# Moving the gated values and the split inputs to other SBUF addresses in a two-block transformer kernel

**Profiler page.** How to read it: one execution, slowest core, us unless ns; L and a number is a source line. 1 busy time by engine, 2 the same in 40 slices (tenths; PEclk the granted TensorE clock), 3 DMA queues, 4 the chain that set the end, 5 groups by cost and what they waited for, 6 DMA issues and landing times. The chain is left out here.

```text
span 2105.1 us, 29266 instructions
## 1 busy us (share of the span) xinstructions
PE 2067.3 (98%) x12240; PEld 1766.4 (84%) x12240; DVE 1364.2 (65%) x2102; ACT 749.5 (36%) x914; POOL 147.8 (7%) x130
## 2 busy tenths in 40 slices
PE   9999999999999999999999999999999999999997
PEld 8979979888888888688888888888888879779997
DVE  5965975876774657547876774655555465666554
ACT  4464464221222543435221222522122252555332
POOL 0400500000002000030000002000000200010001
PEclk9999999999999999999999999999999999999999
DMA  6643654554543310223554543333442334114542
GB/s 236 240 155 134 242 173 161 183 186 171 192 166 121 99 37 9 103 96 113 180 184 173 194 163 117 120 138 113 170 149 89 118 154 140 41 66 154 192 161 90
DMA packets 69227, 301.32 MB, mean 143 GB/s; under 512 B 6128, under 2 KB 24176, under 8 KB 49136
## 3 DMA queue, kind: packets, MB, share of 16 engines
q1 hardware_dynamic: 66384, 290.06, 39.4%
q10 hardware_dynamic: 2720, 9.51, 1.2%
HBM read 298.50 MB, written 1.05 MB: 142 GB/s over the span
## 5 line engine op out<-in xcount | busy, mean ns | idle before, releaser
L413 PE MATMUL PS<-xh,wh 128*128 128x512 f32 (+1 forms) x3708 | 1020.8, 350 | 2.3 <-DVE OA L1503 0.9
L413 PEld LDWEIGHTS PS<-xh,wh 128*128 128x128 f32 x3708 | 671.9, 190 | 93.3 <-issue 1.1
L413 PE MATMUL PS<-xl,wh 128*128 128x512 f32 (+1 forms) x2102 | 718.6, 342 | 0.0
L340 ACT ACTIVATE wh<-raw 128x2048 fp32r<-128x2048 f32 (+3 forms) x225 | 384.7, 1711 | 308.6 <-PE PS L413 229.0
L344 DVE TENSOR_TENSOR wh<-raw,wh 128x2048 fp32r<-128x2048 f32 (+3 forms) x187 | 386.5, 2067 | 120.9 <-ACT wh L340 120.5
L413 PEld LDWEIGHTS PS<-xl,wh 128*128 128x128 f32 x2102 | 400.4, 190 | 44.5
L413 PE MATMUL PS<-HH,wh 128*128 128x512 f32 (+1 forms) x1408 | 396.7, 367 | 0.1
L413 PEld LDWEIGHTS PS<-HH,wh 128*128 128x128 f32 x1408 | 252.7, 188 | 48.8 <-DVE wh L344 0.8
L955 DVE CUSTOM_DVE_ANT_0 NRM<-SQ,CBR 128x1024 f32<-128x1024 f32 x240 | 284.0, 1221 | 5.8
L890 ACT ACTIVATE SI<-PS 128x512 f32<-128x512 f32 (+1 forms) x88 | 48.0, 545 | 590.7 <-PE PS L413 572.7
L413 PE MATMUL PS<-HL,wh 128*128 128x512 f32 (+1 forms) x704 | 258.2, 367 | 0.0
(11 more groups left out here) (381 smaller groups left out, 1989.3 us busy)
## 6 DMA issues: line engine op xcount, KB each, us to landing
raw<-ffi_dram SPq DMA_DIRECT2D x88, 1024.0 KB, 5.0
SQ<-adat_dram SPq DMA_DIRECT2D x120, 512.0 KB, 3.8
raw<-ffo_dram SPq DMA_DIRECT2D x64, 704.0 KB, 4.2
raw<-layer_dram SPq DMA_DIRECT2D x36, 1024.0 KB, 4.9
lent<-layer_dram SPq DMA_DIRECT2D x14, 1024.0 KB, 7.4
raw<-odd_dram SPq DMA_DIRECT2D x12, 1024.0 KB, 4.8
raw<-even_dram SPq DMA_DIRECT2D x9, 1024.0 KB, 4.9
raw<-eout_dram SPq DMA_DIRECT2D x4, 1024.0 KB, 4.9
```

The costliest lines, as they stand in the source:

```text
L340: act.activation(high(i)[:, 0:n], raw[:, i.slot, 0:n], ACT.Copy).then_inc(hi_done, 1)
L413: m = pe.matmul(out, w[rows, o:o + P], x, start=n == 0 and j == 0, stop=n == len(tiles) - 1 and j == 2)
```

**Old kernel.**

| what | value |
|---|---|
| time, median of 3 | 2111.68 us (2107.04 to 2113.06) |
| span of the profiled execution | 2105.1 us |
| PE, matmuls | busy 2067.3 us, 98%, 12,240 |
| PEld, weight loads | busy 1766.4 us, 84% |
| DVE | busy 1364.2 us, 65% |
| ACT | busy 749.5 us, 36% |
| POOL | busy 147.8 us, 7% |
| DMA | 301.32 MB, mean 143 GB/s |
| granted TensorE clock | 9 (90% or more) in all 40 slices |
| longest total wait of PE on one producer | 4.0 us, on NRM at L839 |

**Task.**

```python
D_MODEL, D_FF = 1024, 2816
for l in range(DEPTH):
    xl = post_norm(xl, 0.5 * g1 * swiglu(modulate(xl, sh1, sc1), ffn1_w_in[l], ffn1_w_out[l]))
    xc = post_norm(xc, 0.5 * cg1 * swiglu(modulate(xc, csh1, csc1), ffn1_w_in[l], ffn1_w_out[l]))
    ...
    xl = post_norm(xl, 0.5 * g3 * swiglu(modulate(xl, sh3, sc3), ffn2_w_in[l], ffn2_w_out[l]))
    if not last:
        ...
        xc = post_norm(xc, 0.5 * cg3 * swiglu(modulate(xc, csh3, csc3), ffn2_w_in[l], ffn2_w_out[l]))
```

**Patch.** Only addresses change; no instruction is added, removed or moved. Per partition, as distance from the start of `wh` modulo 512 bytes:

| tile | before | after |
|---|---|---|
| `xh` | 0 | 256 |
| `xl` | 0 | 192 (256 + 448) |
| `HH`, `HL` in stage 0 | 384 | 0 |
| `HH`, `HL` in stage 2 | 384 | 256 |
| `HH`, `HL` in stage 3 | 384 | 64 |
| `HH`, `HL` in stage 5 | 384 | 0 |
| the other buffers at `arena0` | 384 | 64 |

`H_ROOM` is 45 times 512 bytes, so that `HL` has the remainder of `HH`. The steps within `wh` (512 bytes), `xh`, `xl`, `HH` and `HL` (2,048 bytes) are multiples of 512. `X`, `raw`, `rest` and `wh` stay in place; the borrowed homes `lent` and `AM` move with `xh` and `xl`.

```diff
+        H_ROOM = FH * 2 * T * 4 + 512
+        H_AHEAD = {0: 0, 2: 256, 3: 64, 5: 0}
...
+        wh_at = base[0]
         wh = fixed("wh", [P, RING, SLAB], F32R)
         x_at = base[0]
         X = fixed("X", [P, KT, 2 * T])
+        base[0] += 256
+        xh_at = base[0]
         xh = fixed("xh", [P, KT, 2 * T], F32R)
+        base[0] += 448
+        xl_at = base[0]
         xl = fixed("xl", [P, KT, 2 * T], F32R)
+        x_homes = (x_at, xh_at, xl_at)
...
-        ff = phase([("HH", [P, FH, 2 * T], F32R), ("HL", [P, FH, 2 * T], F32R), ("SQ", [P, KT, 2 * T]),
+        ff = phase([("H0", [P, 2 * H_ROOM // 4]), ("SQ", [P, KT, 2 * T]),
                     ("HF", [P, 2, 2 * T]), ("SI", [P, 2, 2 * T]), ("NRM", [P, 4, 2 * T]), ("CBR", [P, 2, D])])
+        hid = {}
+        for m, ahead in H_AHEAD.items():
+            at = arena0 + (wh_at + ahead - arena0) % 512
+            hid[m] = [nc.alloc_sbuf_tensor_at(f"{n}{m}", [P, FH, 2 * T], F32R, offset=at + j * H_ROOM) for j, n in enumerate(("HH", "HL"))]
...
         def pe_ffn(pe, m):
             l, f, j, n = FFN_STAGES[m]
+            HH, HL = hid[m]
...
         def dve_ffn(dve, ch, m):
             l, f, j, n = FFN_STAGES[m]
+            HH, HL = hid[m]
```

More of the change, by code:

```diff
@@ L229, in build @@
         X = fixed("X", [P, KT, 2 * T])
+        base[0] += 256
+        xh_at = base[0]
         xh = fixed("xh", [P, KT, 2 * T], F32R)
+        base[0] += 448
+        xl_at = base[0]
         xl = fixed("xl", [P, KT, 2 * T], F32R)
-        lent = [nc.alloc_sbuf_tensor_at(f"lent{n}", [P, KT, 2 * T], F32, offset=x_at + n * KT * 2 * T * 4)[:, :, T:2 * T]
+        x_homes = (x_at, xh_at, xl_at)
+        lent = [nc.alloc_sbuf_tensor_at(f"lent{n}", [P, KT, 2 * T], F32, offset=x_homes[n])[:, :, T:2 * T]
                 for n in range(LENT_RING)]
-        AM = [nc.alloc_sbuf_tensor_at(f"AM{d}", [P, 4, 2 * T], F32, offset=x_at + (1 + d) * KT * 2 * T * 4) for d in range(2)]
+        AM = [nc.alloc_sbuf_tensor_at(f"AM{d}", [P, 4, 2 * T], F32, offset=x_homes[1 + d]) for d in range(2)]
         const = fixed("const", [P, CONST_N])
@@ L626, in build @@
         WIDTH = [2 * T, 2 * T, 2 * T, 2 * T, T, T]
-        SQ, HF, SI, NRM, HH, HL = (ff[n] for n in ("SQ", "HF", "SI", "NRM", "HH", "HL"))
+        SQ, HF, SI, NRM = (ff[n] for n in ("SQ", "HF", "SI", "NRM"))
         c2 = ev["c2"]
```

**After the run.** The edit hardly moved the run time (-0.24%).

| | before | after |
|---|---|---|
| median of 20 executions | 2109.26 us (2103.95 to 2113.06) | 2104.74 us (2099.09 to 2106.82) |
| ratio, 95% interval | | 0.9976 (0.9969 to 0.9983) |
| profiled execution: span | 2105.1 us | 2100.3 us |
| PE busy | 2067.3 us, 98% | 2061.9 us, 98% |
| PEld busy | 1766.4 us | 1761.7 us |

What follows compares the result with a forecast made beforehand. The prediction took TensorE, busy 98% of the span, to bound the kernel. From 2111.7 us it took off 10.6 us (HH, HL) and 2 us (xh, xl), giving about 2099 us, with a range of 2070 to 2120 us.

Steps and rivals of the forecast that it cites:

- Only the pace of TensorE's matmuls can move the time: Whole kernel: TensorE is busy 98% of the span, so the change acts through its matmul pace or not at all.
- The address explains why HH and HL ran at 233.3 ns and xh and xl at 226.7 ns: Matmuls by moving operand: the pace differs by where the operand stands, remainder 0 or 384 bytes past it; an inference.
- HH and HL save 10.6 us: Stages 0, 2, 3: 1584 wide matmuls gain 6.7 ns each, 10.6 us; the 256-wide ones of stage 5 at nothing.
- xh and xl save 2 us: Matmuls of xh and xl, moved from remainder 0 to 256 and 192: a gain of 2 us entered.
- a balance of two guesses: 3426 wide matmuls of xh and xl: 6.7 ns each would be 23 us either way; 2 us gain entered.
- the clock taken as full: Whole kernel: TensorE taken as busy 98% of the span at full granted clock; no clock term in the sum.
- The strongest case for slower: xh and xl lose 6.7 ns per matmul, 23 us; HH and HL gain only 3.5 us; about 2131 us; chance 0.22.

**Why the prediction was right in direction and too large in size.**

**The cause, and what it is worth.** The main cause of the measured outcome is the distance, counted modulo 512 bytes, between the moving operand of a matmul and the weights in `wh`. The kernel went from 2109.26 to 2104.74 us, 0.24% less; the forecast was about 0.6% less, and gave a change within 0.3% a chance of 0.18. The gated values `HH` and `HL` stood 384 bytes past the weights before, where a wide matmul (512 columns) takes 233.3 ns from start to start; at 0 and 256 it takes 226.7 ns, at 64 228.9 ns. Of the 4.8 us between the two profiled executions, the gated values `HH` and `HL` gave 8.7 us (9.1 us won in the wide matmuls, 0.5 us lost in the narrow ones), the wide matmuls of `xh` and `xl` took 7.9 us back, their narrow ones won 7.4 us, other matmuls lost 0.9 us, and stretches at half clock (1.2 of 2.4 GHz) cost 2.5 us more. With `HH` and `HL` alone moved the kernel took 2101.4 us against 2110.31 us; with `xh` and `xl` alone moved it took 2113.16 us. The gain is that of the gated values.

**Only the pace of TensorE's matmuls can move the time: right.** PE is busy 98% in both, and the busy time of VectorE, ScalarE and GpSimd changed by less than half a microsecond.

**The address explains why HH and HL ran at 233.3 ns and xh and xl at 226.7 ns: right, now shown.** It was an inference from one difference between two groups. With the weights alone moved by 384 bytes, `HH` and `HL` went from 233.3 to 227 ns without moving, and `xh` and `xl`, brought to a distance of 128, went from 226.7 to 233.3 ns. Neither had moved modulo 512 bytes; what changed for both is where the weights stand. The Trainium skill, TensorE: Matmul & The Clock Gate, section "Step-by-step: what each phase is for", states that "Loading the next tile's weights doesn't steal SBUF read bandwidth from the running matmul." By that sentence one would expect the place of the weights to be worth nothing to the running matmul; measured, it is worth 6.6 ns per wide matmul, and the measurement decides. Whether it is the reading of the weights that costs this is not shown: that reads of the two operands meet in SBUF is a guess. Nor do the runs tell whether a matmul's own weights count or those loaded while it runs.

**HH and HL save 10.6 us: right in kind, 1.9 us too large.** The step assumed that all three stages with wide matmuls reach the pace of distance 0. Distances 0 (stage 0) and 256 (stage 2) do, 233.3 to about 226.8 ns and 3.4 us in each, but 64 (stage 3) reaches only 228.9 ns, 2.3 us. And the narrow matmuls (256 columns) of stage 5, entered at nothing, lost 0.5 us when their distance went from 384 to 0.

**xh and xl save 2 us: the step that failed.** The change moves the split inputs `xh` and `xl` from distance 0 to 256 and 192, and the forecast entered a gain of 2 us for it. That was a balance of two guesses about 3,426 wide matmuls, with no row on either; there are 3,818 in all, and it left out the narrow ones, which are the more numerous (4,184). Measured, the wide ones lose 2.2 ns each, 7.9 us, and the narrow ones win about 2 ns each, 7.4 us, so that the two widths come to a loss of 0.5 us. That the term is only 2.5 us off is luck: two effects of over 7 us each, neither of them priced in the forecast, nearly cancel. With `xl` at 256 beside `xh` and `HH` and `HL` as in the change (the other buffers 64 bytes further on), both effects are gone: wide at 226.7 ns, narrow at 120.0 ns, and the kernel at 2101.49 us. So what the move of `xh` and `xl` did hangs on `xl` standing at 192, and it was a trade between widths, not a gain.

**Clock: not in the sum.** The forecast took the granted clock as full. It is 1.00 but for a few stretches of 3 to 10 us at the lower of the two levels, most of them in stage 1 and at the end: in one window of 15 us in stage 1 it was 0.89 before and 0.66 after, with PE busy throughout and 103 matmuls done before, 78 after. In these executions one thousandth of mean granted clock is worth 1.66 us, and the changed kernel had a mean of 0.9921 against 0.9935: 2.3 us. At equal clock the change is worth 7.9 us, not the 4.5 us of the medians; the part that 2.3 us leaves open is the difference between the means of 47 and 20 executions, 5.6 us, and the medians of 20 each. Whether the new addresses lower the clock stays open: the unchanged kernel itself showed means of 0.9927 and 0.9940 in two sets on one chip.

**The sum.** The forecast was a gain of 12.6 us. Less 1.9 us (`HH`, `HL`), 2.5 us (`xh`, `xl`), 0.9 us (other matmuls) and 2.5 us (half clock), that is the 4.8 us of the profiled pair. The terms with the largest miss are the one for `xh` and `xl` and the clock taken as full. The forecast had no term for the other matmuls, and what made them 0.9 us slower is not isolated: they lost 0.4 us with only `xh` and `xl` moved, where the other buffers stand at 64 as well, and nothing where these stand at 384 or 128. The strongest case for slower was that the new distances of `xh` and `xl` cost 6.7 ns per wide matmul, about 23 us. At 256 and 192 they cost 2.2 ns; a cost of that size came with a distance of 128, when the weights alone were moved: 22.9 us in the wide matmuls of `xh` and `xl`.

**What to carry to other kernels.**

- Where TensorE is busy nearly all the time, compare the start-to-start pace of matmuls of one shape that differ only in operand: a gap of a few nanoseconds between two groups can be an address effect that padding wins back, 8.9 us of 2110 here with the gated values alone moved. Moving the weights alone, with all else in place, tells it from other causes.
- Set the distance for each group of operands and each width by itself, since one shift made wide matmuls slower and narrow ones faster by nearly the same total; a change that moves both groups at once hides that.
- Judge such small changes by pace sums outside half-clock stretches, or at equal granted clock; the medians alone showed 4.5 us of 7.9 us.

**What the runs showed of the hardware.**

Mean start-to-start time of matmuls with 128 x 128 fp32r weights, by distance modulo 512 bytes from weights to moving operand, at full granted clock:

| distance | 512 columns | 256 columns |
|---|---|---|
| 0 | 226.7 ns | 120.0 ns |
| 64 | 228.9 ns | not run |
| 128 | 233.3 ns | 118.7 ns |
| 256 | 226.7 ns | 120.0 ns |
| 256 (xh) and 192 (xl) | 228.9 ns | 117.8 ns |
| 384 | 233.3 ns | 118.7 ns |

Narrow values are those of stage 5. The distances that are fastest at 512 columns, 0 and 256, are the slowest at 256 columns. The values at 0 and 256 agree for both widths, and so do those at 128 and 384, so a distance counted modulo 256 bytes fits all rows of the table as well as one modulo 512; no run tells the two apart. At 384 and at 128 the wide matmuls alternate between about 229 and 238 ns in a pattern that turns with each 512-byte step of the weights, while at 0, 64 and 256 every step repeats the one before. So at 128 and 384 the remainder fixes the mean and not the single matmul. The pace did not follow what else ran: `HH` and `HL` kept 233.3 ns in all six wide stretches of before, with DMA shares from 0.29 to 0.59. The Trainium skill, TensorE: Matmul & The Clock Gate, section "Back-to-back issue gap", gives 518 cycles as the gap of isolated matmuls of 512 columns at the upper clock level, by that figure an estimate of 216 ns; the best pace of these fp32r matmuls in a stream with weight loads is 226.7 ns.
